# Attention on one Trainium2 core: normalising after the value product instead of before the transpose

## The chip, the cores and the metric

The kernel runs on one core of one Trainium2 chip. The metric is the device time of one execution in microseconds (us), the median over repeated runs. Five engines of the core take part: PE (TensorE, matrix products), DVE (VectorE), ACT (ScalarE), POOL (GpSimd) and SP (SyncE, which issues most of the transfers). Each engine works through its own list of instructions in the order in which the program gives them; engines wait for each other through semaphores.

## The reference

The program is a two-layer trunk over 256 latent tokens and 256 context tokens with 1024 features. Layer 0 mixes Fourier groups and a state-space scan, layer 1 is attention, and each is followed by an MLP. What the change touches is the attention of layer 1, for the latent tokens alone:

```python
s_loc = jnp.where(valid, s_loc, NEG_INF)                  # window heads (8 query heads, 2 kv heads)
p = jax.nn.softmax(jnp.concatenate([s_loc, s_ctx, s_sink], axis=-1), axis=-1)
o = einsum("bnhgqs,bnshd->bnqhgd", p_loc, vb) + einsum("bnhgqc,bchd->bnqhgd", p_ctx, vc)
...
s_loc = jnp.where(col_ok, s_loc + bias, NEG_INF)          # neighbourhood heads (8 heads)
p = jax.nn.softmax(jnp.concatenate([s_loc, s_ctx], axis=-1), axis=-1)
o = einsum("bhrwku,brkuhd->brwhd", p_loc, vg) + einsum("bhrwc,bchd->brwhd", p_ctx, vc)
...
ol = jnp.concatenate([window, neighbourhood], axis=-1) @ w_out
```

A softmax weight is an exponential over the sum of its row. Dividing the exponentials by the sum before the product with the values, or dividing the product afterwards, gives the same output.

## The kernel before, in words

The whole program is one list of steps, written by `script()`. Every engine walks through that list and issues what belongs to it, so the order of the list is the order of each engine's queue. The attention part is written by the loop over `j` at the end of `script()`:

```python
for j in range(-1, n + 1):
    for kind, i in (("S", j + 2), ("ohi", j - 2), ("max", j + 1), ("scale", j), ("olo", j - 2), ("exp", j + 1), ("PT", j), ("O", j - 1)):
```

There are 16 attention steps i. Step i handles a pair of heads t = i // 2 and one block of 128 queries qt = i % 2; the two heads of the pair are called par 0 and par 1. Steps 0 to 7 are window heads, steps 8 to 15 neighbourhood heads. Keys are 512 in all (256 latent, 256 context). A step goes through these stages:

- **S** (PE, L2333): two products of 64 rows give the scores of both heads, 128 queries by 512 keys each, in two PSUM banks. Even steps use one pair of banks and odd steps another, so S of step i waits until the exponentials of step i-2 have read theirs.
- **max** (DVE, L1831 to L1842): adds the mask or the bias to the scores in PSUM, takes the row maximum, and writes its negative into the small tile `sm`. `sm` has three slots, i % 3.
- **exp** (ACT, L1351): exponentials of both heads from PSUM to the SBUF tile `prob`, with the row sums into `sm` (the records called ACTIVATION_READ_ACCUMULATOR); window heads also get the exponential of their sink (L1354).
- **scale** (DVE, L1851 to L1858): adds the sink's share to the sum (window heads), takes the reciprocal, and multiplies both heads' `prob` by it in place.
- **PT** (PE, L2342): eight transposes of `prob`, four for each head, into one PSUM bank for each head; ACT copies these to `pT` (L1362). There is one pair of banks for it, so PT of step i also waits for the copies of step i-1.
- **O** (PE, L2358): eight products with the values add up 64 feature rows for each head into columns 128·qt of a bank `Opair` shared by steps 2t and 2t+1.
- **ohi** and **olo**, once for a pair t: ACT writes the rounded `a_hi` from `Opair` (L1366), DVE writes the remainder `a_lo` (L1863). These feed the output projection.

In the loop, round j issues S of step j+2, PT of step j and O of step j-1 on PE; max of step j+1 and scale of step j on DVE; exp of step j+1 and the copies of PT of step j on ACT; and, when j is odd, ohi and olo of the pair whose second step is j-2. On DVE `olo` comes after max and scale of its round. After the last round follow `grow` (eight transposes on PE, L2171, and two copies on ACT) and the output projection `outO` (L1892, L1885), whose weights are split by ACT (L1018) and DVE (L1377).

Semaphores that matter: `bank_full`/`bank_free` for a PSUM bank written and read out, `exp_done`, `rs_done` (reciprocal), `prob_done` (scaled weights), `pT_done` (copies), `pv_done` (O), `ohi_done`.

Of the kernel before, what the change touches and what calls it, by code (L numbers as in the profile page):

```python
# [14 lines left out]
ALU = mybir.AluOpType  # L15
ACT = mybir.ActivationFunctionType
# [321 lines left out]
def trunk(nc, x, ctx, w_mod, vectors, w_ff1, w_ff2, w_in_even, w_dt, w_out_even, w_in_odd, rpb_na, w_out_odd,  # L338
# [45 lines left out]
    for st in steps:  # L384
# [32 lines left out]
        elif k == "grow":  # L417
            for q in range(2):
                job((k, q), B_TOK[q], freed=("grow_done", q + 1))
        elif k == "htok":  # L420
            for q in range(4):
                job((k, q), B_TOK[q], freed=("htok_done", q + 1))
        elif k == "mlp":
            unit[st] = len(consumed)
            assert n_gemm % 2 == 0
            n_h += FF_CHUNKS * KT
            for i, b in enumerate(B_GEMM):
                job(st + (b,), b, freed=("h_done", n_h - 1 + i), n=FF_CHUNKS * KT)
            if st[1] == 0:
                job(st + ("mrow",), B_AUX[1], filled=("mfull_done", MG1), freed=("row_done", NR0 + MG1))  # L430
                job(st + ("mcol",), B_TR, filled=("mcol_done", NR0 + MG1), freed=("modc_done", NR0 + MG1))
            consumed += [None] * (FF_CHUNKS * 2 * KT - 4) + [(f"full{b}", in_full[b] - i) for i in (1, 0) for b in B_GEMM]
        elif k == "xin":
            n_h += 1
            job(st, X_BANKS[n_x % 5] if n_x < 8 else X_BANKS[n_x % 3], freed=("h_done", n_h))
            n_x += 1
        elif k == "xnt":
            job(st, X_BANKS[n_x % 5] if n_x < 8 else X_BANKS[n_x % 3], freed=("xnt_done", st[1] + 1))
            n_x += 1
        elif st == NORM0:  # L440
            pass
        elif k == "lead":
            j = LEADS.index(st[1])
            job(st, B_Y, filled=("shift_done", j + 1), freed=("cvec_done", j + 1))
            if st[1] != NORM_MIX1:
                for i, b in enumerate(B_GEMM):
                    job(st + (i,), LEAD_BANKS[i], filled=(f"full{b}", in_full[b] + 1), freed=("zr_done", 2 * j + i + 1))
        elif k == "norm":
            n_sq += 1
            n_var += 1  # L450
            job(st, B_AUX[0], freed=("var_done", n_var))
        elif k == "dtraw":
            job(st, B_AUX[0], freed=("dtrow_done", 1))
        elif k == "dtcol":
            job(st, B_AUX[0], freed=("dtv_done", 1))
        elif k == "arow":
            job(st, B_AUX[0], freed=("arow_done", 1))
        elif k == "dtcum":
            job(st, B_AUX[0], freed=("dtx_done", 2))
            job(st + ("tot",), B_AUX[0], freed=("dtx_done", 3))  # L460
        elif k == "dftw":
            for q in range(2):
                job(st + (q,), (B_AUX[0], B_Y)[q], freed=("vf_done", 2 * st[1] + q + 1))
        elif k == "dfts":
            n_mix += 1
            job(st, B_TR, freed=("mix_done", n_mix))
        elif k == "toks":
            job(st, (B_TR, B_Y)[nk % 2], freed=("xdt_done", nk))
        elif k == "ynorm":
            n_mix += XT  # L470
        elif k == "vtok":
            job(st, B_TR, freed=("vtok_done", nk))
        elif k == "ysum":
            n_var += 1
            job(st, B_TR, freed=("var_done", n_var))
        elif k == "state":
            job(st, (B_AUX + (B_Y,))[(nk - 1) % 3], freed=("ent_done", nk))
        elif k == "cb":
            job(st, B_AUX[0])
        elif k == "hstat":  # L480
            job(st, B_AUX[n_aux % 2], freed=("hv_done", nk))
            n_aux += 1
        elif k == "yoff":
            for i, (q, none) in enumerate((("f", SCAN_F[0]), ("b", SCAN_B[0]))):
                if st[2] != none:
                    job(st + (q,), B_SEG + i)
        elif k == "y":
            job(st, (B_Y, B_TR)[(nk - 1) % 2])
        elif k == "rot":
            job(st, B_Y)  # L490
        elif k == "dup":
            job(st + (0,), B_TR, freed=("kd_done", 1))
            job(st + (1,), B_TR, freed=("kd_done", 2))
        elif k == "S":
            for par in range(2):
                job(st + (par,), (B_SEG, B_GEMM[0])[st[1] % 2] + par)
        elif k == "PT":
            for par in range(2):
                job(st + (par,), (B_TR, B_AUX[0])[par], freed=("pT_done", 2 * st[1] + par + 1))
        elif k == "O" and st[1] % 2 == 0:  # L500
            t = st[1] // 2
            job(("Opair", t), (B_Y, B_AUX[1])[t % 2], freed=("split_done", 5 * KT + t + 1), filled=("pv_done", 4 * t + 4))
    steps_of = lambda kind: [q for q in steps if q[0] == kind]
    gemms = steps_of("gemm")
    n_even = sum(g[1] in ("conv", "fn", "z", "outA", "outB") for g in gemms)
# [5 lines left out]
    with ExitStack() as stack:  # L511
# [129 lines left out]
        for name, w in (("cos", SEQ), ("sin", SEQ), ("perm", P), ("dup0", P), ("dup1", P), ("heads", P),  # L641
# [32 lines left out]
                 "th_done xbc_done hs_done btok_done xdt_done xw_done ent_done seg_done g_done y_done zt_done gate_done gated "  # L674
                 "ysq_done mix_done mixhi_done hr_done hq_done hidhi_done hid_done qraw_done qn_done rope_done "
                 "vT_done vtok_done kd_done max_done exp_done rs_done prob_done pT_done pv_done ohi_done "
                 "fin_done out_in vhi_done vsplit_done pair_used zr_done cvec_done crow_done ccol_done shift_done shh_done shl_done uo_done ahi_done").split()
        S = {n: sem(n) for n in names}
        (arow_done, rows_out, coef_half, grow_done, htok_done, unit_done, sines_done, hv_done, mfull_done, dtrow_done, acc_sq, tmp_sq, mu_used, row_done, mcol_done, modc_done, sil_done, hi_done, lo_done, c0_in, dft_in, xsq_done, xrms_done, xr_done, xn_done, xnt_done, xu_done, c1_in, vec_in, wdt_in, bias_in, dve_seq, act_seq,
         consts_set, vt_done, silc_done, th0_done, h_done, sq_done, var_done, rstd_done, nt_done,  # L680
# [1 line left out]
         uf_done, vf_done, pad_done, acc_done, th_done, xbc_done, hs_done, btok_done, xdt_done, xw_done, ent_done, seg_done,  # L682
         g_done, y_done, zt_done, gate_done, gated, ysq_done, mix_done, mixhi_done, hr_done, hq_done, hidhi_done,
         hid_done, qraw_done, qn_done, rope_done, vT_done, vtok_done, kd_done, max_done,
         exp_done, rs_done, prob_done, pT_done, pv_done, ohi_done, fin_done, out_in, vhi_done, vsplit_done, pair_used, zr_done, cvec_done, crow_done, ccol_done, shift_done, shh_done, shl_done, uo_done, ahi_done) = (S[n] for n in names)
        x_in = [sem(f"x_in{t}") for t in range(NCH)]

        def signalled(what):
# [3 lines left out]
        def filled(key):  # L692

            what, n = filled_by[key]
            return signalled(what), n
# [100 lines left out]
        def st_S(i, par):  # L796
            return ("S", i, par)

        def exponential_done(i, par):

            if ATTN[i][0] < 4:
                return exp_done, i + 1
            what, n = freed_by[st_S(i, par)]
            return signalled(what), n

# [206 lines left out]
        def _(act):  # L1012
# [39 lines left out]
            for st in steps:  # L1052
# [302 lines left out]
                elif k == "PT":  # L1355
                    i = st[1]
                    if i >= 2:
                        act.wait_ge(pv_done, 2 * (i - 1))
                    for par in range(2):
                        b = jobs[st + (par,)][0]  # L1360
                        act.wait_ge(*filled(st + (par,)))
                        nc.scalar.activation(pT[:, i % 2, par, :], ps[:, b, :], ACT.Copy).then_inc(signal(pT_done), 1)  # L1362
                elif k == "ohi":
                    b = jobs[("Opair", st[1])][0]
                    act.wait_ge(*filled(("Opair", st[1])))
                    nc.scalar.activation(a_hi[:, st[1], 0:SEQ], ps[:, b, 0:SEQ], ACT.Copy).then_inc(signal(ohi_done), 1)  # L1366


        @block.vector
        def _(dve):  # L1370
# [42 lines left out]
            for st in steps:  # L1413
# [402 lines left out]
                elif k == "max":  # L1816
                    i = st[1]
                    t, qt = ATTN[i]
                    b = jobs[st_S(i, 0)][0]
                    for par in range(2):  # L1820
                        dve.wait_ge(*filled(st_S(i, par)))
                    if t < 4:
# [20 lines left out]
                elif k == "scale":  # L1843
# [4 lines left out]
                        dve.wait_ge(*exponential_done(i, par))  # L1848
                    src = row(1)
                    if t < 4:  # L1850
                        v.tensor_tensor(row(5), row(1), row(2), ALU.add).then_inc(signal(dve_seq), 1)  # L1851
                        dve.wait_ge(*latest())
                        src = row(5)
                    v.reciprocal(row(4), src).then_inc(signal(rs_done), 1)
                    dve.wait_ge(*latest())
                    for par in range(2):
                        pr = prob[:, i % 3, par, :]
                        v.tensor_scalar(pr, pr, sm[:, 4, i % 3, par:par + 1], None, ALU.mult).then_inc(signal(prob_done), 1)  # L1858
                elif k == "olo":
                    t = st[1]  # L1860
                    dve.wait_ge(ohi_done, t + 1)
                    b, _ = jobs[("Opair", t)]
                    v.tensor_tensor(a_lo[:, t, 0:SEQ], ps[:, b, 0:SEQ], a_hi[:, t, 0:SEQ].bitcast(F32), ALU.subtract).then_inc(signal(split_done), 1)  # L1863
                elif k == "out":
                    dve.wait_ge(grow_done, 2)
                    dve.wait_ge(htok_done, 4)
# [9 lines left out]
        def _(pe):  # L1876
# [42 lines left out]
            for st in steps:  # L1919
# [414 lines left out]
                elif k == "PT":  # L2334
                    i = st[1]
                    for par in range(2):
                        pe.wait_ge(prob_done, 2 * i + par + 1)
                        b = jobs[st + (par,)][0]
                        if free_before[st + (par,)]:
                            pe.wait_ge(*emptied(st + (par,)))  # L2340
# [3 lines left out]
                elif k == "O":  # L2344
# [10 lines left out]
                    for kk in range(NCH):  # L2355
                        for par in range(2):
# [2 lines left out]
                                     start=(kk == 0), stop=(kk == NCH - 1), skip_group_check=True)  # L2359
                            if kk == NCH - 1:  # L2360
                                ins.then_inc(pv_done, 1)


_INS = ["x", "ctx", "w_mod", "vectors", "w_ff1", "w_ff2", "w_in_even", "w_dt", "w_out_even", "w_in_odd", "rpb_na", "w_out_odd"]
# [68 lines left out]
```

## Time and profile before

| what | value |
|---|---|
| median of 3 runs | 1242.51 us (1242.48 to 1243.22) |
| profiled execution, its own time | 1242.16 us |
| span of its records | 1240.4 us |
| PE busy | 1169.1 us (94%) |
| DVE busy | 853.9 us (69%) |
| ACT busy | 600.2 us (48%) |
| attention, from the scores of step 2 to the start of `grow` | 970.13 to 1023.35 us |

The profiled execution is 1.8 us longer than its span and 0.35 us under the median. Busy times are sums over a span with many stages, so what limits the attention is read from that stretch alone. In a timeline row the first number is the start, the second the length of a merged run of records, then engine, line, operation, output<-inputs, shape and count; a bracket tells how long the engine sat idle before it and what ended that. One fp32 product on PE leaves two records, a transpose one.

### The profile page before, as it was taken

How to read it: one execution, taken by the hardware profiler on the slowest of the kernel's cores; microseconds unless marked ns; L12 is line 12 of the kernel's file. 1: busy time of each engine (PE TensorE's matmuls, PEld its weight loads, DVE VectorE, ACT ScalarE, POOL GpSimd, SP SyncE). 2: the span in 40 equal slices, each digit the busy share in tenths (PEclk: the TensorE clock that was granted, in tenths of full speed). 3: DMA queues.
4: the chain of work that ended last, by engine and by line, in shares of the span. 5: the costliest groups of instructions: out<-in, count | busy, mean ns of one | idle time of the engine just before them, and what ended most of it. 6: DMA issues, size and time to landing. Idle time of an engine off the chain costs nothing. (4 is left out here: it accounts for less than half of the span.)

```text
span 1240.4 us, 17247 instructions
## 1 busy us (share of the span) xinstructions
PE 1169.1 (94%) x6430; PEld 935.1 (75%) x6430; DVE 853.9 (69%) x1254; ACT 600.2 (48%) x1048; POOL 87.2 (7%) x73
## 2 busy tenths in 40 slices
PE   5999899998998999999999999999699899999998
PEld 3567676776766787876887887887588569898997
DVE  5563796987966566876684783897467986755655
ACT  5431465637466436721331421446645676744543
POOL 0000102010020024000000000043000004000000
PEclk9999999999999999999999999999899999999999
DMA  9856333232321224453543543631234004455554
GB/s 361 345 220 229 102 129 94 102 119 64 127 83 64 81 87 156 161 180 135 189 150 136 203 152 118 227 133 63 93 107 157 18 1 137 153 187 188 185 187 153
DMA packets 49892, 179.12 MB, mean 144 GB/s; under 512 B 5216, under 2 KB 7584, under 8 KB 47776
## 3 DMA queue, kind: packets, MB, share of 16 engines
q1 hardware_dynamic: 49536, 177.66, 41.2%
q8 instruction: 43, 0.70, 0.2%
q10 hardware_dynamic: 288, 0.56, 0.1%
q14 instruction: 25, 0.20, 0.1%
HBM read 177.05 MB, written 1.15 MB: 144 GB/s over the span
## 5 line engine op out<-in xcount | busy, mean ns | idle before, releaser
L1377 DVE TENSOR_TENSOR w_lo<-raw,w_hi 128x1024 fp32r<-128x1024 f32 x206 | 262.9, 1276 | 105.7 <-ACT w_hi L1018 105.5
L1018 ACT ACTIVATE w_hi<-raw 128x1024 fp32r<-128x1024 f32 x206 | 216.8, 1053 | 201.2 <-DMA raw<-in_w_ff 162.3
L1885 PE MATMUL ps<-a_hi,w_hi 128*128 128x512 f32 (+1 forms) x820 | 299.6, 365 | 0.0
L1885 PE MATMUL ps<-a_hi,w_lo 128*128 128x512 f32 (+1 forms) x820 | 289.7, 353 | 0.0
L1885 PE MATMUL ps<-a_lo,w_hi 128*128 128x512 f32 (+1 forms) x820 | 289.4, 353 | 0.0
L1885 PEld LDWEIGHTS ps<-a_hi,w_hi 128*128 128x128 f32 x820 | 155.9, 190 | 24.3 <-issue 2.1
L1885 PEld LDWEIGHTS ps<-a_lo,w_hi 128*128 128x128 f32 x820 | 155.9, 190 | 22.8 <-issue 0.5
L1885 PEld LDWEIGHTS ps<-a_hi,w_lo 128*128 128x128 f32 x820 | 155.8, 190 | 21.3
L1885 PE MATMUL ps<-b_hi,w_hi 128*128 128x512 f32 x304 | 119.7, 394 | 0.8 <-DVE hT L1771 0.7
L1885 PE MATMUL ps<-b_lo,w_hi 128*128 128x512 f32 x304 | 118.5, 390 | 0.0
L1885 PE MATMUL ps<-b_hi,w_lo 128*128 128x512 f32 x304 | 118.4, 389 | 0.0
L1745 DVE SCALAR_TENSOR_TENSOR macc<-mring,silc,macc 128x1536 f32<-128x1536 f32 x56 | 103.5, 1889 | 0.0
L1885 PEld LDWEIGHTS ps<-b_hi,w_hi 128*128 128x128 f32 x304 | 57.2, 188 | 16.8 <-DVE hT L1771 1.9
L1892 PE MATMUL ps<-a_hi,w_hi 128*128 128x512 f32 (+1 forms) x188 | 67.5, 359 | 1.9 <-DVE a_lo L1508 1.6
L1885 PEld LDWEIGHTS ps<-b_hi,w_lo 128*128 128x128 f32 x304 | 57.1, 188 | 12.0
L1885 PEld LDWEIGHTS ps<-b_lo,w_hi 128*128 128x128 f32 x304 | 57.2, 188 | 11.4
L1892 PE MATMUL ps<-a_lo,w_hi 128*128 128x512 f32 (+1 forms) x188 | 65.7, 349 | 0.0
L1892 PE MATMUL ps<-a_hi,w_lo 128*128 128x512 f32 (+1 forms) x188 | 65.6, 349 | 0.0
L1327 ACT ACTIVATE hr<-ps 128x512 f32<-128x512 f32 x30 | 17.8, 595 | 95.7 <-PE ps L1885 62.8
L1583 DVE SCALAR_TENSOR_TENSOR cacc<-cpad,vec,cacc 128x512 f32<-128x512 f32 x80 | 60.1, 752 | 2.8
L1231 ACT ACTIVATE ey<-ey,acum 128x128 f32<-128x128 f32 x192 | 59.2, 388 | 0.0
L1771 DVE SCALAR_TENSOR_TENSOR hT<-ps,mod,hT 128x256 f32<-128x256 f32 x64 | 27.9, 477 | 41.7 <-PE ps L1885 41.7
(287 smaller groups left out, 1765.7 us busy)
## 6 DMA issues: line engine op xcount, KB each, us to landing
raw<-in_w_ff SPq DMA_DIRECT2D x128, 512.0 KB, 3.5
mring<-in_w_mod SPq DMA_DIRECT2D x32, 768.0 KB, 5.1
raw<-in_w_in_even SPq DMA_DIRECT2D x36, 512.0 KB, 5.7
mring<-in_w_mod SPq DMA_DIRECT2D x16, 1024.0 KB, 6.3
ey<-acum_rows SPq DMA_DIRECT2D x32, 384.0 KB, 4.9
raw<-in_w_in_odd SPq DMA_DIRECT2D x18, 512.0 KB, 3.5
mhalf<-in_w_mod SPq DMA_DIRECT2D x16, 512.0 KB, 9.7
raw<-in_w_out_even SPq DMA_DIRECT2D x16, 512.0 KB, 3.5
```

The lines of the kernel that those rows point to most:

```text
L1018: nc.scalar.activation(w_hi[:, u % RING, :, :], raw[:, u % RING, :, :], ACT.Copy).then_inc(hi_done, 1)
L1231: nc.scalar.activation(ey[:, di, r, :], ey[:, di, r, :], ACT.Relu, scale=-1.0, bias=acum[:, st[3], head_col(st) + r:head_col(st) + r + 1]) ...
L1327: nc.scalar.activation(hr[:, m % 2, 0:ntok], ps[:, b, 0:ntok], ACT.Relu).then_inc(hr_done, 1)
L1377: v.tensor_tensor(w_lo[:, u % RING, :, :], raw[:, u % RING, :, :], w_hi[:, u % RING, :, :].bitcast(F32), ALU.subtract).then_inc(lo_done, 1)
L1583: v.scalar_tensor_tensor(out=acc, in0=cpad[:, n % 2, :, w:w + SEQ], scalar=convwT[:, w, t:t + 1], in1=acc, op0=ALU.mult, op1=ALU.add).then ...
L1745: ins = v.scalar_tensor_tensor(out=macc[i][:, :], in0=row, scalar=weight, in1=macc[i][:, :], op0=ALU.mult, op1=ALU.add)
L1771: ins = v.scalar_tensor_tensor(out=hs, in0=ps[:, b, SEQ * i:SEQ * i + SEQ], scalar=mod[:, L, 5 * KT + m, i:i + 1], in1=hs, op0=ALU.mult, o ...
L1885: ins = mm(out_ap, w_[:, n % RING, k, :], (x_[k][:, 0:ntok] if type(x_) is list else x_[:, k, 0:ntok]), start=(k == 0 and j == 0), stop=(k ...
L1892: ins = mm(outs[i], w_[:, tiles_[i] % RING, k, :], (x_[k][:, 0:ntok] if type(x_) is list else x_[:, k, 0:ntok]), start=(k == 0 and j == 0) ...
```

## The change

The weights are transposed as ACT leaves them. PE gets two more products for each step: a column of reciprocals in `sm`, read 64 times over as the stationary operand, times the identity, spreads the reciprocals of the 128 queries over the 64 feature rows of the head, into the second half of the `Opair` bank. DVE gets a new `ohi`: it copies that half to SBUF (`rp`) and multiplies the first half by it into `vT`; ACT's `ohi` and DVE's `olo` then read `vT`. `pv_done` counts four for each step instead of two. The reciprocals stay in their slot of `sm` until PE has read them, so max of step i waits, from step 3 on, for O and the new products of step i-3.

```diff
         elif k == "O" and st[1] % 2 == 0:
             t = st[1] // 2
-            job(("Opair", t), (B_Y, B_AUX[1])[t % 2], freed=("split_done", 5 * KT + t + 1), filled=("pv_done", 4 * t + 4))
+            job(("Opair", t), (B_Y, B_AUX[1])[t % 2], freed=("on_done", t + 1), filled=("pv_done", 8 * t + 8))
...
         def exponential_done(i, par):
 
-            if ATTN[i][0] < 4:
-                return exp_done, i + 1
             what, n = freed_by[st_S(i, par)]
             return signalled(what), n
...
                     if i >= 2:
-                        act.wait_ge(pv_done, 2 * (i - 1))
+                        act.wait_ge(pv_done, 4 * (i - 1))
...
                 elif k == "ohi":
-                    b = jobs[("Opair", st[1])][0]
-                    act.wait_ge(*filled(("Opair", st[1])))
-                    nc.scalar.activation(a_hi[:, st[1], 0:SEQ], ps[:, b, 0:SEQ], ACT.Copy).then_inc(signal(ohi_done), 1)
+                    act.wait_ge(on_done, st[1] + 1)
+                    nc.scalar.activation(a_hi[:, st[1], 0:SEQ], vT[:, SEQ * (st[1] % 2):SEQ * (st[1] % 2) + SEQ], ACT.Copy).then_inc(signal(ohi_done), 1)
...
                     b = jobs[st_S(i, 0)][0]
+                    if i >= 3:
+                        dve.wait_ge(pv_done, 4 * (i - 2))
                     for par in range(2):
                         dve.wait_ge(*filled(st_S(i, par)))
...
                     if t < 4:
+                        dve.wait_ge(exp_done, i + 1)
                         v.tensor_tensor(row(5), row(1), row(2), ALU.add).then_inc(signal(dve_seq), 1)
                         dve.wait_ge(*latest())
                         src = row(5)
                     v.reciprocal(row(4), src).then_inc(signal(rs_done), 1)
+                elif k == "ohi":
+                    t = st[1]
+                    dve.wait_ge(*filled(("Opair", t)))
+                    if t >= 2:
+                        dve.wait_ge(ohi_done, t - 1)
+                    b, _ = jobs[("Opair", t)]
+                    v.tensor_copy(rp[:, t % 2, :], ps[:, b, SEQ:2 * SEQ]).then_inc(signal(dve_seq), 1)
                     dve.wait_ge(*latest())
-                    for par in range(2):
-                        pr = prob[:, i % 3, par, :]
-                        v.tensor_scalar(pr, pr, sm[:, 4, i % 3, par:par + 1], None, ALU.mult).then_inc(signal(prob_done), 1)
+                    v.tensor_tensor(vT[:, SEQ * (t % 2):SEQ * (t % 2) + SEQ], ps[:, b, 0:SEQ], rp[:, t % 2, :], ALU.mult).then_inc(signal(on_done), 1)
                 elif k == "olo":
                     t = st[1]
                     dve.wait_ge(ohi_done, t + 1)
-                    b, _ = jobs[("Opair", t)]
-                    v.tensor_tensor(a_lo[:, t, 0:SEQ], ps[:, b, 0:SEQ], a_hi[:, t, 0:SEQ].bitcast(F32), ALU.subtract).then_inc(signal(split_done), 1)
+                    v.tensor_tensor(a_lo[:, t, 0:SEQ], vT[:, SEQ * (t % 2):SEQ * (t % 2) + SEQ], a_hi[:, t, 0:SEQ].bitcast(F32), ALU.subtract).then_inc(signal(split_done), 1)
...
                     for par in range(2):
-                        pe.wait_ge(prob_done, 2 * i + par + 1)
+                        pe.wait_ge(*exponential_done(i, par))
...
                             if kk == NCH - 1:
                                 ins.then_inc(pv_done, 1)
+                    pe.wait_ge(rs_done, i + 1)
+                    for par in range(2):
+                        inverse = sm[:, 4, i % 3, par:par + 1].broadcast_to([P, HD])
+                        mm(ps[HD * par:HD * par + HD, b, SEQ + P * qt:SEQ + P * qt + P], inverse, ident, start=True, stop=True, skip_group_check=True).then_inc(pv_done, 1)
```

The list of steps is the same; what each step issues moves. On DVE, before, one round of the neighbourhood part with an `olo` in it (the last row begins the next max):

```order
L1831 TENSOR_TENSOR ps<-ps,bias 128x2x256 [waits bank_full5,bank_full4]
L1833 TENSOR_REDUCE sm<-ps 128x2 [waits dve_seq]
L1842 TENSOR_SCALAR sm<-sm 128x2 [waits dve_seq]
L1854 RECIPROCAL sm<-sm 128x2 [waits bank_free1,bank_free0]
L1858 TENSOR_SCALAR prob<-prob,sm 128x512 [waits rs_done]
L1858 TENSOR_SCALAR prob<-prob,sm 128x512
L1863 TENSOR_TENSOR a_lo<-ps,a_hi 128x256 [waits ohi_done]
L1831 TENSOR_TENSOR ps<-ps,bias 128x2x256 [waits bank_full1,bank_full0]
```

On DVE, after, such a round (the lines of the changed kernel are up to 8 off those of the profile):

```order
L1861 COPY rp<-ps 128x256 [waits ohi_done,pv_done]
L1863 TENSOR_TENSOR vT<-ps,rp 128x256 [waits dve_seq]
L1830 TENSOR_TENSOR ps<-ps,bias 128x2x256 [waits bank_full5,bank_full4,pv_done]
L1832 TENSOR_REDUCE sm<-ps 128x2 [waits dve_seq]
L1841 TENSOR_SCALAR sm<-sm 128x2 [waits dve_seq]
L1854 RECIPROCAL sm<-sm 128x2 [waits bank_free1,bank_free0]
L1867 TENSOR_TENSOR a_lo<-vT,a_hi 128x256 [waits ohi_done]
L1830 TENSOR_TENSOR ps<-ps,bias 128x2x256 [waits bank_full1,bank_full0,pv_done]
```

The two multiplications of the weights are gone; a copy and a multiplication of the finished tile stand ahead of the max, and they and every max wait for `pv_done`.

On PE, before, one round: scores, the transposes of both heads (the two rows of waits), O, and the next scores:

```order
L2342 MATMUL ps<-c_56,prob 128x128 [waits pT_done,prob_done]
L2342 MATMUL ps<-c_56,prob 128x128 x3
L2358 MATMUL ps<-pT,vtok 64x128 [waits pT_done]
L2358 MATMUL ps<-pT,vtok 64x128 x7
L2333 MATMUL ps<-kT,qT 128x512 [waits bank_free1,bank_free0]
```

On PE, after, the same place:

```order
L2346 MATMUL ps<-c_56,prob 128x128 [waits pT_done,bank_free5]
L2346 MATMUL ps<-c_56,prob 128x128 x3
L2362 MATMUL ps<-pT,vtok 64x128 [waits pT_done]
L2362 MATMUL ps<-pT,vtok 64x128 x7
L2369 MATMUL ps<-c_56,sm 64x128 [waits rs_done]
L2369 MATMUL ps<-c_56,sm 64x128
L2337 MATMUL ps<-kT,qT 128x512 [waits bank_free1,bank_free0]
```

The transposes wait for the exponentials (`bank_free`) instead of the scaled weights, and the two spreading products stand between O and the next scores.

## Rows read from the trace of the kernel before

**Rows 1.** Busy time in two stretches, cut at scores of steps 4 and 14

```profile
core 0: us, PE busy (x) PEld busy (x) DVE busy (x) ACT busy (x) POOL busy (x), PEclk, DMA share, GB/s
977.51:1010.62 33.11, 31.62 (x283) 20.11 (x281) 31.73 (x81) 26.89 (x70) 0.00 (x0) 1.00 0.01 1
1010.62:1023.35 12.73, 11.32 (x122) 8.30 (x121) 9.29 (x22) 9.14 (x22) 0.00 (x0) 1.00 0.01 1
```

**Rows 2.** Timeline of DVE: olo of pair 3, max 11, scale 10, max 12

```profile
1002.33 0.42 DVE L1863 TENSOR_TENSOR a_lo<-ps,a_hi 128x256 fp32r<-128x256 f32 x1
1002.66 0.69 DVE L1831 TENSOR_TENSOR ps<-ps,bias 128x512 f32<-128x512 f32 x1
1003.38 1.22 DVE L1833 TENSOR_REDUCE sm<-ps 128x2 f32<-128x1024 f32 x1
1004.92 0.88 DVE L1858 TENSOR_SCALAR prob<-prob,sm 128x512 f32<-128x512 f32 x2
1005.72 0.69 DVE L1831 TENSOR_TENSOR ps<-ps,bias 128x512 f32<-128x512 f32 x1
```

**Rows 3.** Timeline of PE: scores of step 4, rounds 10 to 12, `grow`

```profile
977.51 1.13 PE L2333 MATMUL ps<-kdup,qT 64*128 64x512 f32 x4
...
1005.46 1.09 PE L2342 MATMUL ps<-c,prob 128*128 128x128 f32 x8 [0.17 <-DVE prob L1858]
1006.49 1.09 PE L2358 MATMUL ps<-pT,vtok 128*64 128x128 f32 x16
1007.51 1.13 PE L2333 MATMUL ps<-kT,qT 64*128 64x512 f32 x4
1008.57 1.09 PE L2342 MATMUL ps<-c,prob 128*128 128x128 f32 x8
...
1010.62 1.13 PE L2333 MATMUL ps<-kT,qT 64*128 64x512 f32 x4
...
1023.35 1.09 PE L2171 MATMUL ps<-c,mod 128*128 128x128 f32 x8
```

**Rows 4.** Timeline of ACT: exponentials of step 11, copies of step 10, ohi

```profile
1004.85 0.69 ACT L1351 ACTIVATE prob<-ps,sm 128x512 f32<-128x512 f32 x1 [0.89 <-DVE sm L1842]
1005.52 0.68 ACT L1351 ACTIVATE prob<-ps,sm 128x512 f32<-128x512 f32 x1
1006.09 0.20 ACT L1351 ACTIVATION_READ_ACCUMULATOR prob<-ps,sm 128x1 f32 x1
1006.22 1.08 ACT L1362 ACTIVATE pT<-ps 128x512 f32<-128x512 f32 x2
1007.65 0.38 ACT L1366 ACTIVATE a_hi<-ps 128x256 fp32r<-128x256 f32 x1 [0.35 <-PE ps L2358]
```

**Rows 5.** Waits from 968 to 1024 us: the one that the change removes

```profile
PEld ps L2342 <- DVE prob L1858: 16.7, 16, 1.9
```

**Rows 6.** Groups by line and shape: DVE records near the added copy and multiplication

```profile
L1815 DVE COPY kdup<-ps 128x512 f32<-128x512 f32 x2 | 1.4, 692 | 1.2 <-PE ps L2318 1.2
L1831 DVE TENSOR_TENSOR ps<-ps,c 128x256 f32<-128x256 f32 x8 | 3.4, 425 | 1.6 <-PE ps L2333 1.6
L1716 DVE CAST b_hi<-hq 128x256 fp32r<-128x256 f32 x32 | 9.3, 291 | 18.4 <-ACT hq L1293 18.4
```

**Rows 7.** Timeline: end of exponentials 0, scores of step 2, exponentials of step 1

```profile
969.77 0.21 ACT L1351 ACTIVATION_READ_ACCUMULATOR prob<-ps,sm 128x1 f32 x1
970.13 1.13 PE L2333 MATMUL ps<-kdup,qT 64*128 64x512 f32 x4 [1.06 <-ACT prob L1351]
971.40 0.69 ACT L1351 ACTIVATE prob<-ps,sm 128x512 f32<-128x512 f32 x1 [1.32 <-DVE sm L1840]
```

**Rows 8.** Timeline after the attention: third weight tile split, its product

```profile
1026.20 1.23 DVE L1377 TENSOR_TENSOR w_lo<-raw,w_hi 128x1024 fp32r<-128x1024 f32 x1 [0.77 <-ACT w_hi L1018]
1030.12 0.39 PE L1885 MATMUL ps<-a_hi,w_hi 128*128 128x256 f32 x1
```

**Rows 9.** Busy time and granted clock of two stretches where PE is mostly idle

```profile
568.00:572.00 4.00, 0.98 (x9) 0.37 (x12) 4.00 (x3) 0.00 (x0) 0.00 (x0) 0.87 0.39 131
966.00:970.00 4.00, 1.74 (x9) 0.72 (x8) 2.36 (x5) 3.04 (x8) 0.00 (x0) 1.00 0.38 131
```

More of the change, by code:

```diff
@@ L676, in trunk @@
                  "vT_done vtok_done kd_done max_done exp_done rs_done prob_done pT_done pv_done ohi_done "
-                 "fin_done out_in vhi_done vsplit_done pair_used zr_done cvec_done crow_done ccol_done shift_done shh_done shl_done uo_done ahi_done").split()
+                 "on_done fin_done out_in vhi_done vsplit_done pair_used zr_done cvec_done crow_done ccol_done shift_done shh_done shl_done uo_done ahi_done").split()
         S = {n: sem(n) for n in names}
@@ L684, in trunk @@
          hid_done, qraw_done, qn_done, rope_done, vT_done, vtok_done, kd_done, max_done,
-         exp_done, rs_done, prob_done, pT_done, pv_done, ohi_done, fin_done, out_in, vhi_done, vsplit_done, pair_used, zr_done, cvec_done, crow_done, ccol_done, shift_done, shh_done, shl_done, uo_done, ahi_done) = (S[n] for n in names)
+         exp_done, rs_done, prob_done, pT_done, pv_done, ohi_done, on_done, fin_done, out_in, vhi_done, vsplit_done, pair_used, zr_done, cvec_done, crow_done, ccol_done, shift_done, shh_done, shl_done, uo_done, ahi_done) = (S[n] for n in names)
         x_in = [sem(f"x_in{t}") for t in range(NCH)]
```

## The prediction, as it was written before the result was known

> **What bounds the kernel now.** I read the busy time by stretch first. From the scores of step 4 to those of step 14, ten steps take 33.11 us, and in them DVE is busy 31.73 us and PE 31.62 us [rows 1]: two engines are nearly full, so neither can be relieved without asking about the other. The timelines tell which one sets the pace. DVE goes from one max to the next without a pause, 1002.66 to 1005.72, 3.06 us, with the two multiplications of the weights filling the last 0.80 us, 1004.92 to 1005.72; every second round an olo adds 0.33 us (1002.33 to 1002.66) [rows 2]. PE, where nothing holds it, goes from scores to transposes in 1.06 us, from transposes to O in 1.03 us and from O to scores in 1.02 us, 3.11 us together [rows 3]; it waits for the scaled weights, and the table of waits puts 16.7 us, 16 times, on that edge [rows 5]. So DVE bounds the stage, PE lies just under it, and ACT has room (26.89 of 33.11 us) [rows 1].
>
> **The change, part by part.** *Removed:* the two multiplications, 0.80 us of DVE a step. That alone would let DVE run ahead and leave PE as the bound. *Moved:* the wait of the transposes, from the scaled weights to the exponentials. The reciprocal now has to be there only for the spreading products, which stand one round later on PE; it is ready some microseconds before, so I cost that wait at nothing. ACT's ohi and DVE's olo change their source only.
>
> *Added on PE:* two products a step of the shape of O's. O's eight products leave sixteen records in 1.02 us including the switch behind them [rows 3]; four more records are 0.25 us. No row shows a product with one column read 64 times over. Bounds: nothing at all, or 0.52 us (half of the 1.03 us that eight transposes of 128 columns take [rows 3], if four records cost as much as four of these). I take 0.25, the row of the same tile. PE's own round becomes 3.11 + 0.25 = 3.36 us.
>
> *Added on DVE, once a pair:* a copy of 128x256 from PSUM and a multiplication with one operand in PSUM. A copy of twice the width from PSUM took 692 ns, the same as an addition of that width in the timeline, and an addition of 128x256 in PSUM 425 ns [rows 2, 6]; so 0.42 us for each. Bounds for the copy: 0.29 (a cast of that size from SBUF) and 0.69 [rows 6].
>
> *Added waits, and this is what I think decides.* DVE works in order. The new ohi of an odd round j waits for O and the spreading products of step j-2, and max of step j+1 stands behind it in the queue; besides, each max from step 3 on waits for O of the step three before it. Before, max of step j+1 waited only for its scores, which PE issues ahead of the transposes and O of the same round. Now it starts after the whole round. Who waits for that max: the exponentials of step j+1, and for those the scores of step j+3 and everything behind them on PE. Even steps thus form a ring that goes once around for two steps. Its sum, from the start of the scores of one even step to those of the next:
>
> 1. scores to O on PE: 1.06 + 1.03 = 2.09 us; O 1.09 us to its end, and 0.25 us for the spreading products: 3.43 us [rows 3].
> 2. handover from PE to a reader: 0.07 us (O ends at 1006.49 + 1.09 = 1007.58, ACT's read starts at 1007.65) [rows 3, 4].
> 3. copy 0.42 + 0.03 (the pause between dependent DVE records, 1002.66 + 0.69 to 1003.38), then the multiplication's slot of 0.33 us, as an olo of that width has it: 0.78 us [rows 2].
> 4. max, from the start of its addition to the exponentials: 1002.66 to 1004.85, 2.19 us [rows 2, 4].
> 5. exponentials of both heads, 1004.85 to 1006.09 + 0.20: 1.44 us [rows 4].
> 6. handover to the scores: 969.77 + 0.21 to 970.13, 0.15 us [rows 7].
>
> Together 8.06 us for two steps. The ring of the odd steps has no ohi and fits inside: after an even exponential starts, DVE needs some 0.3 us for reciprocal and olo, then 2.19 us for the odd max, then 1.44 + 0.15 us pass, 4.1 us in all, while PE is still in the even round until 1.59 + 3.36 = 4.95 us. PE has 6.72 us of work in 8.06 us and stands still once in each ring. Before, two steps took 33.11 / 5 = 6.62 us. From scores 4 to scores 14 that is 5 × 8.06 = 40.3 us against 33.11: **+7.2 us**.
>
> *Head.* Up to step 3 the wait is not there, and the transposes of step 0 no longer wait for scaling. The exponentials of step 1 start at 971.40 as now [rows 7]; + 1.44 + 0.15 gives the scores of step 3 at 972.99, + 2.09 O of step 0 at 975.08, + 1.02 + 0.25 the scores of step 4 at 976.35, against 977.51 [rows 3]: **-1.2 us**.
>
> *Tail.* Today it takes 12.73 us from scores 14 at 1010.62 to `grow` at 1023.35 [rows 3]. After: the exponentials of step 14 start 3.43 + 0.07 + 0.78 + 2.19 = 6.47 us after the scores of step 14. ACT then has exponentials (1.37 us to the next instruction) and copies of step 13 (1.08 us) [rows 4]: 8.92. Only one pair of banks holds transposes, so the second half of step 14's follows at 9.0 and O of step 13 at 9.5, with its products until 10.8. ACT goes on with the exponentials and copies of the last steps: copies 14 end at 8.92 + 1.37 + 1.08 = 11.4, the second half of transposes 15 (0.5 us) lets O of step 14 start at 12.0. ACT's ohi waits for DVE's two new instructions until 11.8, copies 15 end at 13.2, the last O starts at 13.3, and `grow` 1.27 us later, at 14.55: **+1.8 us**.
>
> *Behind it.* The last ohi and olo now take about 1.7 us instead of 0.9, beside `grow` and the first 14 of the 16 parts of the first output pair, whose last parts alone need them. ACT comes to its next weight tile about 0.9 us later; DVE finished its part of the third tile at 1026.20 + 1.23 = 1027.43, PE needs it at 1030.12 [rows 8]. Covered. All later loads wait for PE to free a slot, so they shift along.
>
> Sum: -1.2 + 7.2 + 1.8 = +7.8 us on the profiled execution's 1242.16 us, 1249.9 us; the median lies 0.35 us above that execution: **1250.2 us**. With both unknown costs at their low ends (0.25 us less in nine rounds, 0.13 in six pairs) it is 1247.2, at their high ends (0.27 more in nine, 0.27 in six) 1254.2.
>
> **Rivals.**
>
> *PE is the next bound, and the ring is slack (not slower).* If the new waits were always met in time, PE's 3.36 us a step would set the pace. Scores 4 to 14: 33.6 us, +0.5; head -1.2; tail two full rounds, two without scores and a last O, 2 × 3.36 + 2 × 2.30 + 1.27 = 12.6, -0.1; together -0.8, 1241.7 us. For it: PE is already 31.62 of 33.11 us busy, so it is the natural next bound [rows 1]. Against it: it decides only where the ring is under 6.72 us, 1.34 us less than its sum, and even with copy, multiplication and products at nothing it is 7.03. It needs an engine queue or a semaphore to behave otherwise than these rows show.
>
> *DVE's relief is what counts (faster).* DVE loses 0.80 us and gains 0.39 a step: 0.41 × 10 from scores 4 to 14, with head and tail about -6.5 us, 1236. PE's 3.36 us a step speaks against it; it needs the spreading products and some of the switches to be free.
>
> *The clock falls.* PE now stands still for 1.3 us in each ring. In the trace the clock fell to a mean of 0.87 of 2.4 GHz, that is to 1.2 GHz for part of the time, where PE was busy 0.98 of 4 us, but stayed at full where it was busy 1.74 of 4 us [rows 9]; a ring has 6.72 of 8.06. At 1.2 GHz a round's 3.43 us would double; once in each of five rings this gives +17 us, 1267. The Trainium skill, "TensorE: Matmul & The Clock Gate", section "A second HAM failure mode: psum-queue depth-cycling", describes a kernel whose PE idled briefly between groups of products, bank after bank, and whose clock swung between its two levels for that. By that rule this change is worse than I forecast; here the trace does not agree for such short pauses: it shows 1.00 all through the attention, with PE waiting 16 times [rows 1, 5].
>
> **How the numbers follow.** The ring is made of measured pieces, and only two small prices are unknown: 0.85 for the forecast. PE as the bound 0.08, DVE's relief 0.03, the clock 0.04. A measurement of this kernel can tell about 0.2%, 2.5 us, from no change. Slower by over that: forecast and clock, 0.89, less 0.01 for a ring much cheaper than summed: 0.88. Within it: the PE rival, and that 0.01, 0.09. Faster: 0.03. The range takes the bounds of the two prices, cut a little at the high end, where both would have to be at their worst: 1246.8 to 1253.8; it leaves out the other rivals and less than 0.05 of the forecast's own chance.
>
> **What would show it.** Right: scores of even steps 8.0 us apart; PE idle about 1.3 us ahead of these, released by ACT's exponentials; DVE idle for 2 us or more ahead of the new copy, released by PE's spreading products; no wait for reciprocals; attention about 7.8 us longer, everything behind it unchanged. Wrong: scores of even steps 6.7 us apart with DVE waiting and PE full (PE rival), DVE still without pauses (relief), or a granted clock under 1.00 in the attention. A ring near 8 us with other pieces would mean a price was mis-sized: spreading products not 0.25, copy not 0.42.

## The result and the profile after

| what | before | after |
|---|---|---|
| median | 1242.49 us (1241.61 to 1243.22, 4 runs) | 1251.45 us (1249.45 to 1253.32, 4 runs) |
| profiled execution, span of its records | 1240.4 us | 1249.5 us (own time 1251.38) |
| PE, DVE, ACT busy | 1169.1, 853.9, 600.2 us | 1173.1, 846.1, 599.4 us |
| scores 1 to scores 4 (head) | 9.57 us | 8.37 us |
| scores 4 to scores 14 | 33.11 us | 40.22 us |
| scores 14 to `grow` (tail) | 12.73 us | 16.14 us |

The changed kernel takes 1.0072 times the time of the one before (95% interval 1.0055 to 1.009): slower by 9.0 us, where 1250.2 us, 7.7 more, was forecast. On DVE the change does what it says: 7.8 us of work are gone. The time is longer all the same. The busy time of the two stretches of [rows 1], after the change (PEclk is the clock granted to PE, as a share of 2.4 GHz; the 0.89 of the tail is the subject of the sixth and seventh experiments):

```profile
core 0: us, PE busy (x) PEld busy (x) DVE busy (x) ACT busy (x) POOL busy (x), PEclk, DMA share, GB/s
975.25:1015.47 40.22, 33.69 (x322) 22.47 (x321) 28.94 (x73) 25.80 (x70) 0.00 (x0) 1.00 0.00 1
1015.47:1031.61 16.14, 14.15 (x140) 10.84 (x140) 7.69 (x18) 9.89 (x24) 0.00 (x0) 0.89 0.00 1
```

No engine is full any more: PE is busy 33.69 of 40.22 us, DVE 28.94. So it is waits that hold this stage. DVE's timeline shows which, beside [rows 2]:

```profile
1000.36 0.17 DVE L1854 RECIPROCAL sm<-sm 128x2 f32<-128x2 f32 x1
1002.85 0.42 DVE L1861 COPY rp<-ps 128x256 f32<-128x256 f32 x1 [2.32 <-PE ps L2369]
1003.31 0.42 DVE L1863 TENSOR_TENSOR vT<-ps,rp 128x256 f32<-128x256 f32 x1
1003.65 0.69 DVE L1830 TENSOR_TENSOR ps<-ps,bias 128x512 f32<-128x512 f32 x1
1004.37 1.22 DVE L1832 TENSOR_REDUCE sm<-ps 128x2 f32<-128x1024 f32 x1
1005.63 0.17 DVE L1841 TENSOR_SCALAR sm<-sm 128x2 f32<-128x2 f32 x1
1005.71 0.17 DVE L1854 RECIPROCAL sm<-sm 128x2 f32<-128x2 f32 x1
1005.79 0.41 DVE L1867 TENSOR_TENSOR a_lo<-vT,a_hi 128x256 fp32r<-128x256 f32 x1
1006.17 0.70 DVE L1830 TENSOR_TENSOR ps<-ps,bias 128x512 f32<-128x512 f32 x1
```

DVE stands still for 2.32 us ahead of the copy, for PE's spreading products (L2369). The max of step 10 (1003.65) had its scores at 999.38 + 1.13 = 1000.51 us, in the next view, but it stands behind the copy and the multiplication in DVE's queue. PE's timeline of the same round, beside [rows 3]:

```profile
999.38 1.13 PE L2337 MATMUL ps<-kT,qT 64*128 64x512 f32 x4 [1.32 <-ACT prob L1349]
1000.44 1.09 PE L2346 MATMUL ps<-c,prob 128*128 128x128 f32 x8
1001.46 1.09 PE L2362 MATMUL ps<-pT,vtok 128*64 128x128 f32 x16
1002.39 0.39 PE L2369 MATMUL ps<-c,sm 128*64 128x128 f32 x4
1002.70 1.13 PE L2337 MATMUL ps<-kT,qT 64*128 64x512 f32 x4
...
1007.42 1.13 PE L2337 MATMUL ps<-kT,qT 64*128 64x512 f32 x4 [1.32 <-ACT prob L1349]
```

The scores of step 10 start at 999.38, those of step 12 at 1007.42: 8.04 us for two steps, and ahead of each of them PE waits 1.32 us for ACT's exponentials. ACT's timeline closes the loop, beside [rows 4]:

```profile
1003.76 0.42 ACT L1363 ACTIVATE a_hi<-vT 128x256 fp32r<-128x256 f32 x1 [0.86 <-DVE vT L1863]
1005.83 0.69 ACT L1349 ACTIVATE prob<-ps,sm 128x512 f32<-128x512 f32 x1 [1.65 <-DVE sm L1841]
...
1007.08 0.20 ACT L1349 ACTIVATION_READ_ACCUMULATOR prob<-ps,sm 128x1 f32 x1
```

Scores to the end of the products 1002.39 + 0.39 - 999.38 = 3.40 us; handover 0.07; copy and multiplication, 1002.85 to 1003.65, 0.80; max, to 1005.83, 2.18; exponentials, to 1007.28, 1.45; handover 0.14. Together 8.04 us. ACT's rounding of `a_hi` lies beside this loop: behind it ACT is idle for another 1.65 us until the max is there.

Between scores 4 and 14 PE is idle for 40.22 - 33.69 = 6.53 us, all of it ahead of scores: 1.32 us at steps 8, 10, 12 and 14, and 0.53 and 0.71 us at steps 5 and 6. The first of these two comes from the wait for a slot of `sm`, which shows by itself only once, at step 3: that max waited 2.49 us for the products of step 0, and so the scores of step 5 came late. The loop hides it: the scores of step 6 start 8.04 us after those of step 4 all the same (975.25 and 983.29).

In the table of waits over the attention, where [rows 5] held the scaled weights, there now stand the two edges of the loop (us in total, times, longest; the second row includes two waits of the head, 1.06 and 0.71 us):

```profile
DVE rp L1861 <- PE ps L2369: 17.5, 8, 3.5
...
PE ps L2337 <- ACT prob L1349: 8.3, 8, 1.3
```

### The profile page after: what moved, and what is told of

It reads as the page before. It is cut to its first block, busy times and chain, and to the rows that moved or that the text cites. A ratio compares the mean times of both kernels' runs of the same rounds, so it can differ in the third digit from the quotient of the medians.

```text
span 1249.5 us, 17367 instructions
## 1 busy us (share of the span) xinstructions
PE 1173.1 (94%) x6494; PEld 940.8 (75%) x6494; DVE 846.1 (68%) x1238; ACT 599.4 (48%) x1048; POOL 88.3 (7%) x73
## 4 chain that ended last, share of the span: by engine, by line
PE 68%; DVE 17%; ACT 7%; issue 5%; DMA 3%; POOL 0%; SPq 0%; DVEq 0%; POOLq 0%; ACTq 0%
PE ps L1889 41%; PE ps L1896 9%; PE ps L2183 7%; DVE cacc L1580 4%; DVE macc L1742 2%; ACT ey L1229 1%; DMA mhalf<-in_w_mod 1%; PE ps L1981 1%; DMA raw<-in_w_ff 1%; PE ps L1912 1%; DVE ey L1656 1%; DVE mixF L1682 1%; DVE xbc L1593 1%; PE ps L2362 1%; PE ps L2337 1%
```

## Experiments

My theory: the cost is the loop that DVE's queue order and the wait for a slot of `sm` close; the added work itself is hidden. Rivals: the added products on PE are the cost; the slot wait alone is.

**1. A fourth slot, so that no max waits for PE's products of three steps before.**

```diff
-        sm = place("sm", [P, 6, 3, 2])
+        sm = place("sm", [P, 6, 4, 2])
...
-                    if i >= 3:
-                        dve.wait_ge(pv_done, 4 * (i - 2))
```

(and `i % 4` wherever a slot of `sm` is named)

> The changed kernel with four slots of sm instead of three, so that the wait of each max for the products of the step three before it is not needed; DVE's ohi stays ahead of the max. My theory (ring through ohi, in DVE's queue): the ring of the even steps is unchanged, scores of even steps 8.0 us apart, 1250 to 1252 us. Rival A (the wait for the slot is the cost): scores 3.36 us apart, 1241 to 1244 us. Rival B (PE's added products are the cost): unchanged, 1250 to 1252 us.

Measured: 1251.25 us, 1.0071 times the kernel before (1.0057 to 1.0084). Scores 4 to 14 take 40.23 us, the tail 14.57. Without the slot wait nothing changes as long as the copy and the multiplication stand ahead of max: these wait for the same products.

**2. Copy and multiplication behind max and reciprocal, the slot wait kept.** The one kind of step is split in two, so that DVE's part and ACT's part can stand at different places; `olo` follows two rounds later.

```diff
-        for kind, i in (("S", j + 2), ("ohi", j - 2), ("max", j + 1), ("scale", j), ("olo", j - 2), ("exp", j + 1), ("PT", j), ("O", j - 1)):
+        for kind, i in (("S", j + 2), ("max", j + 1), ("scale", j), ("onorm", j - 2), ("olo", j - 4), ("exp", j + 1), ("PT", j), ("ohi", j - 2), ("O", j - 1)):
...
-                elif k == "ohi":
+                elif k == "onorm":
```

(the second pair of lines is in DVE's part; ACT's keeps `ohi`; the steps added behind the loop are split in the same way, which is not shown)

> The changed kernel with DVE's copy and multiplication moved behind max and reciprocal of their round, the remainder two rounds later, and ACT's rounding behind its copies; the wait of each max for the step three before it stays. My theory: ohi's 0.78 us leave the ring, but the slot wait keeps it closed at 8.06 - 0.78 = 7.28 us for two steps; scores 4 to 14 in 36.4 us, some 4 us less than the changed kernel, 1247 to 1248 us. Rival A (the slot wait alone): the same as the changed kernel, 1250 to 1252 us. Rival B (PE's products): the same too.

Measured: 1246.37 us, 1.0026 (1.0015 to 1.0036). Scores 4 to 14 take 36.26 us, the tail 15.05. DVE's timeline of this kernel shows what is left:

```profile
1003.03 0.70 DVE L1830 TENSOR_TENSOR ps<-ps,bias 128x512 f32<-128x512 f32 x1 [1.10 <-PE ps L2369]
...
1005.20 0.42 DVE L1861 COPY rp<-ps 128x256 f32<-128x256 f32 x1
1005.66 0.42 DVE L1863 TENSOR_TENSOR vT<-ps,rp 128x256 f32<-128x256 f32 x1
...
1006.95 0.70 DVE L1830 TENSOR_TENSOR ps<-ps,bias 128x512 f32<-128x512 f32 x1 [0.53 <-PE ps L2369]
```

The copy no longer waits. Now max itself waits for the spreading products (L2369), which is the slot wait. Without copy and multiplication the pieces of the loop add up to 3.40 + 0.07 + 2.18 + 1.45 + 0.14 = 7.24 us for two steps, and 36.26 / 5 = 7.25 were measured. Each of the two edges closes a loop; the queue order's is the longer one and hides the other.

**3. Both edits together.** Every piece of work that the change adds is still done.

> Both edits together: four slots and no slot wait, and ohi behind max and reciprocal. The work of every engine is that of the changed kernel. My theory: the ring is open, PE is the bound at 3.36 us a step, scores 4 to 14 in 33.6 us, no pause ahead of the last transposes, 1241 to 1242.5 us. Rival B (PE's products or DVE's added work are the cost in themselves): 1250 to 1252 us.

Measured: 1242.13 us, 0.9996 (0.9987 to 1.0005). Busy time of the two stretches:

```profile
976.00:1009.26 33.26, 33.26 (x322) 22.29 (x320) 27.40 (x70) 27.29 (x70) 0.00 (x0) 1.00 0.01 1
1009.26:1021.54 12.28, 12.28 (x142) 9.41 (x141) 6.92 (x17) 9.17 (x22) 0.00 (x0) 1.00 0.01 1
```

PE is full to the last hundredth, each step takes 3.33 us, and DVE waits for PE's scores, no more for its products:

```profile
1002.63 0.17 DVE L1852 RECIPROCAL sm<-sm 128x2 f32<-128x2 f32 x1
1003.88 0.70 DVE L1828 TENSOR_TENSOR ps<-ps,bias 128x512 f32<-128x512 f32 x1 [1.09 <-PE ps L2335]
```

The two loops were the whole cost. What remains is the first rival of the prediction, PE as the next bound: 33.26 us where it said 33.6. From the scores of step 1 to `grow` this kernel takes 53.92 us, against 55.41 before; a gain of 1.5 us lies under what the measurement can tell.

**4. Without the spreading products.** DVE copies the first half of the bank in place of the second.

```diff
-                    pe.wait_ge(rs_done, i + 1)
-                    for par in range(2):
-                        inverse = sm[:, 4, i % 3, par:par + 1].broadcast_to([P, HD])
-                        mm(ps[HD * par:HD * par + HD, b, SEQ + P * qt:SEQ + P * qt + P], inverse, ident, start=True, stop=True, skip_group_check=True).then_inc(pv_done, 1)
...
-                    v.tensor_copy(rp[:, t % 2, :], ps[:, b, SEQ:2 * SEQ]).then_inc(signal(dve_seq), 1)
+                    v.tensor_copy(rp[:, t % 2, :], ps[:, b, 0:SEQ]).then_inc(signal(dve_seq), 1)
```

(counts of `pv_done` halved)

> The changed kernel without the two spreading products on PE; DVE copies and multiplies the value products by themselves, so the normalisation is left out of the output. My theory: the ring stays, shorter by 0.25 us: 7.8 us for two steps, some 2 us less in all, 1248.5 to 1250 us. Rival B (the products are the cost): 1241 to 1244 us.

Measured: 1250.0 us, 1.0057 (1.0043 to 1.0071); scores 4 to 14 take 39.13 us. The products' share of a loop is (40.22 - 39.13) / 5 = 0.22 us, and the loop stands without them.

**5. The other way round: the kernel before, with spreading products that nobody reads.** Four slots, so that no new wait comes with them.

```diff
+                    pe.wait_ge(rs_done, i + 1)
+                    for par in range(2):
+                        inverse = sm[:, 4, i % 4, par:par + 1].broadcast_to([P, HD])
+                        mm(ps[HD * par:HD * par + HD, b, SEQ + P * qt:SEQ + P * qt + P], inverse, ident, start=True, stop=True, skip_group_check=True).then_inc(pv_done, 1)
```

(counts of `pv_done` doubled; `sm` gets four slots, `i % 4`, as in the first experiment)

> The kernel before, with DVE scaling the weights as before, plus the two spreading products of each step on PE, whose results nobody reads (four slots of sm, so that no max waits for PE). It leaves nothing out; the added products change no output. My theory (the queue order on DVE is the cost, PE's added work is hidden): PE's own round grows from 3.11 to about 3.33 us, beside DVE's 3.31 a step, so scores 4 to 14 take 33.3 to 33.9 us (33.11 before) and the whole is 0.2 to 1.5 us above the kernel before, 1242.7 to 1244.4. Rival (the added products are the cost): scores 4 to 14 near 40 us and 1250 or more.

Measured: 1243.62 us, 1.001 (1.0 to 1.0019), 1.1 us more than the kernel before on that chip:

```profile
977.49:1011.07 33.58, 33.40 (x323) 22.28 (x321) 32.14 (x80) 26.70 (x70) 0.00 (x0) 1.00 0.01 1
```

The products fill PE's gaps, 33.40 of 33.58 us, and cost 0.47 us in ten steps. They are not the cost of the change.

**6. The tail: work for PE in its pause.** In the changed kernel's profiled execution the tail took 16.14 us, 1.6 more than forecast; in the first experiment, with the same order in the queues, it took 14.57. Its PE timeline, which [rows 3] answers to:

```profile
1021.81 0.39 PE L2369 MATMUL ps<-c,sm 128*64 128x128 f32 x4
1024.01 1.78 PE L2346 MATMUL ps<-c,prob 128*128 128x128 f32 x8 [1.81 <-ACT pT L1360]
1025.72 1.98 PE L2362 MATMUL ps<-pT,vtok 128*64 128x128 f32 x16
1027.48 0.45 PE L2369 MATMUL ps<-c,sm 128*64 128x128 f32 x4
1027.87 1.09 PE L2346 MATMUL ps<-c,prob 128*128 128x128 f32 x8
```

After a pause of 1.81 us the eight transposes take 1.78 us and O 1.98, where each takes 1.09 elsewhere. The granted clock of the stretches around it, in the same profile:

```profile
1022.00:1024.00 2.00, 0.19 (x4) 0.02 (x1) 1.97 (x3) 2.00 (x6) 0.00 (x0) 1.00 0.00 0
...
1025.50:1027.50 2.00, 2.00 (x20) 1.78 (x20) 0.00 (x0) 1.38 (x4) 0.00 (x0) 0.50 0.00 0
1027.50:1031.00 3.50, 3.33 (x46) 2.75 (x46) 1.35 (x4) 1.39 (x3) 0.00 (x0) 0.98 0.00 0
```

0.50 of 2.4 GHz is the lower level, 1.2 GHz. So PE got work for the pause:

```diff
                 elif k == "PT":
                     i = st[1]
+                    if i == 14:
+                        pe.wait_ge(on_done, 6)
+                        for q in range(14):
+                            nc.tensor.transpose(ps[:, B_AUX[1], 0:P], ident, ident)
```

> The changed kernel, with 14 transposes of the identity that nobody reads, on PE ahead of the transposes of step 14, in the pause of 1.8 us that PE has there. Theory of the tail (that pause lets the clock fall, and the records at the lower clock make up the 1.6 us by which the tail was longer than summed): granted clock 1.00 from the scores of step 14 to grow, O and transposes there at 1.0 to 1.1 us each, and the stretch 14.4 to 14.8 us instead of 16.14; in all 1 to 2 us less than the changed kernel of the same chip. Rival (the tail is longer because of waits that my sum left out, and the clock only goes with them): the stretch stays at 15.9 us or more whatever the clock is.

Measured: the clock is 1.00 in the tail, O and transposes take 1.09 to 1.12 us, and the tail is 14.57 us, as the clock theory has it. The expected gain did not come: 1251.41 us, 1.0065 (1.0052 to 1.0078), against 1250.09 of the changed kernel on the same chip (below). In this kernel's profiled execution the clock fell elsewhere, about 40 us behind the attention, and the changed kernel's own tail had kept its clock. So this run alone does not show that the pause lowers the clock.

**7. The changed kernel once more.**

> The changed kernel once more, as it is. The ring theory: even scores again 8.0 to 8.1 us apart, scores 4 to 14 40.2 us. For the tail: 16.1 us where the granted clock falls in it, 14.5 to 14.6 where it does not; if the fall depends on the pause of 1.8 us alone it comes again, if it hangs on chance it may not, as in the run with four slots, which had the same pauses and a clock of 1.00.

Measured: 1250.09 us, 1.0055 (1.0042 to 1.0068). Scores 4 to 14 take 40.21 us again. The tail:

```profile
1026.43 1.11 PE L2346 MATMUL ps<-c,prob 128*128 128x128 f32 x8 [1.81 <-ACT pT L1360]
1027.47 1.09 PE L2362 MATMUL ps<-pT,vtok 128*64 128x128 f32 x16
1028.39 0.39 PE L2369 MATMUL ps<-c,sm 128*64 128x128 f32 x4
```

and its busy time:

```profile
1017.89:1032.46 14.57, 12.58 (x141) 9.35 (x141) 7.68 (x18) 9.89 (x24) 0.00 (x0) 1.00 0.01 1
```

The same kernel, the same pause of 1.81 us, the clock at 1.00 and a tail of 14.57 us. This settles the tail: its waits are those of the forecast's sum, and the other 16.14 - 14.57 = 1.57 us are the clock. From the scores of step 1 to `grow` this execution takes 63.16 us, 7.75 more than before; forecast were 7.8.

No version beat the kernel before by more than can be measured. In the third experiment's kernel PE is full, so a gain would have to take work off PE.

## Why the prediction held, and where it missed

- **What bounds.** Two engines nearly full, DVE first: the fifth experiment shows how near PE was, 33.40 of 33.58 us with 0.22 us a step added.
- **Prices.** Products 0.25 us a step: O to the next scores is 1.24 us (1001.46 to 1002.70) where it was 1.02, so 0.22, and the fourth experiment gives 0.22 too. Copy and multiplication 0.42 each: 0.42 and 0.42. No wait for the reciprocals appears. All lie within 0.03 us of their prices.
- **The ring.** Summed 8.06 us, measured 8.04, each of the six pieces within 0.03. Scores 4 to 14: 40.3 forecast, 40.22 measured. The first and third experiments show that it is the queue order that sets it: the slot wait, which the prediction named in the same breath, lies hidden under it, and costs only once the order is mended (36.26 against 33.26 us). The third moves DVE's two instructions, ACT's `ohi` and `olo` together; which of these moves could be spared was not tried.
- **Rivals.** PE as the bound was priced at 1241.7 us; that is the third experiment's kernel, 1242.13, where the loop is cut, and not the changed one. DVE's relief (1236) falls with it: relieved of the loop, PE is full. Of the clock's +17 us there is one fall, +1.6, outside the ring. One reading behind that rival was wrong: the 16 waits of [rows 5] are those of PE's weight loads (PEld), which overlap its products. PE itself waited for the scaled weights 8 times before the change, and between scores 4 and 14 never for more than 0.40 us; only single pauses at the two ends, 0.96 to 1.23 us, came near 1.3. The 1.00 of that trace said less about a pause of 1.3 us in every turn of the loop than the prediction took it to say:

```profile
PE ps L2342 <- DVE prob L1858: 4.6, 8, 1.2
```

- **Head.** -1.2 forecast, 8.37 against 9.57 us measured. The 2.49 us that max of step 3 waits for its slot fall here; they change nothing up to the scores of step 4.
- **Tail.** +1.8 forecast; +3.4 in the profiled execution of the result, +1.8 in the repeat (14.57 against 12.73). The term is right at the full clock. The step that failed is in the rival of the clock: I weighed the ring's pauses of 1.3 us, wrote that the trace does not agree for such short pauses, and left the longest pause, that of the tail, which my own sum contains, without a price. One of the prediction's own signs of being wrong, a granted clock under 1.00 in the attention, did show: 0.89 in the tail. The ring's pauses never lowered the clock, in any of these profiles; the one of 1.81 us did in the result's profile, and did not in the first experiment's and the repeat's. The Trainium skill, "TensorE: Matmul & The Clock Gate", section "A second HAM failure mode: psum-queue depth-cycling", tells of a bf16 kernel whose brief idling between groups of products made its clock swing. By that rule the ring should have swung; the traces show 1.00 there throughout; in the attention the clock falls only in the tail, once in the result's profile and once in the fourth experiment's.
- **Behind it.** "Everything unchanged": from `grow` to the end of the span 217.9 us in the result's profile against 217.0 before, 217.4 in the repeat. The fifth kernel, which has the order of before, shows 216.5, so differences of this size are no effect of the change that these runs could show.
- **The sum.** The forecast's terms, -1.2 + 7.2 + 1.8 on 1242.16 us, make 1249.96, and 1250.3 with the 0.35 us; the prediction wrote 0.1 less. In the result's profile: attention 64.73 - 55.41 = +9.3, behind it +0.8, and it began 1.06 us earlier; +9.1 of span. The result's median lies 1.25 us above the forecast, and the repeat's 0.1 below it; the fall of the clock is worth 1.57 us in the execution that shows it, and in how many of the others it fell is not to be seen without their profiles.

## What to carry to other kernels

When a change moves an instruction ahead of another on an in-order engine, follow what the moved one waits for all the way around: if that chain comes back to the same engine, sum its pieces and divide by the number of steps it spans, since the loop can bound a stage in which no engine is full. Put work that finishes an old step behind the work that starts a new one in the queue, and give its small inputs a slot more; here the two together gave back all that the change had cost, 7.6 to 9.0 us by the runs above; the slot alone gave back nothing, the order alone somewhat more than half. Two edges that lead to the same late event hide each other, so take them away singly and together before one is called harmless.

## What the runs showed that I had not expected

The clock fell after a pause of PE of 1.81 us in one profiled execution (transposes 1.78 us and O 1.98 in place of 1.09, 1.57 us in all), and in two others with the same pause it stayed at 1.00; after 2.03 us, in the fourth experiment, it fell too. The profiles of the second, third and sixth experiments show a fall some 40 us behind the attention. In the sixth PE had waited there for DVE's `a_lo` for 0.80 and 0.83 us; in the repeat the same two waits, 0.79 and 0.83 us, passed at 1.00. The pause alone does not decide it. One difference lies far ahead of the attention: from 385 to 390 and from 390 to 395 us the granted clock is 0.66 and 1.00 in the result's profile and the sixth experiment's, but 0.50 and 0.82 in the first's, 0.53 and 0.79 in the repeat's, the two that kept 1.00 through the pause. So the sixth profile is the one that resembles the result's, and with PE at work in the pause its tail kept 1.00. That fits the pause as one part of the cause, but it is one execution of each; what the other part is stays open.
